# The opening of a two-block transformer kernel: condition weights on GpSimd's queue, token copies without a wait, first statistics in column groups

## The edit

The second group's four loads move from SyncE's queue to GpSimd's, behind the masks. VectorE no longer waits for the small vectors before it copies the tokens. The first norm's statistics are summed by `quarters_tensor` into four groups of 32 columns, which ScalarE copies and one more matmul adds up; the turns of the small vectors and ScalarE's sigmoid of the conditions come after the sums of the groups.

```diff
-        QUARTERED = ["hg_post_a", ...
+        QUARTERED = ["hg_pre", "hg_post_a", ...
@@ norm_scalar
-            between()
             if name in QUARTERED:
                 act.wait_ge(quarters_summed, QUARTERED.index(name) + 1)
-                act.wait_ge(normed, sq_base[name])
+                if norm_no[name]:
+                    act.wait_ge(normed, sq_base[name])
                 S.activation(root[:, at:at + n], stat(name, n), ACT.Copy).then_inc(quarters_kept, 1)
+            between()
             act.wait_ge(stat_summed, norm_no[name] + 1)
@@ quarters_tensor
-            pe.wait_ge(root_ready, norm_no[name])
+            if norm_no[name]:
+                pe.wait_ge(root_ready, norm_no[name])
@@ block.sync
-            for j in range(4):
-                sp.dma_start(ada1_mem[:, 2 * j:2 * j + 2, :], wk["ada_w"][0][:, 2 * j:2 * j + 2, 1024:2048]).then_inc(ada1_loaded[j], 16)
@@ block.tensor
+            quarters_tensor(pe, "hg_pre", lambda k: hT[:, k, :], T)
             pe.wait_ge(vec_loaded, 16 * N_VEC)
             ...
             mm.then_inc(vec_turned, 1)
-            norm_tensor(pe, "hg_pre", lambda k: hT[:, k, :], ones, T)
+            whole_tensor(pe, "hg_pre", T)
             pe.wait_ge(sil_ready, 1)
@@ block.vector
-            dve.wait_ge(vec_loaded, 16 * N_VEC)
@@ block.gpsimd
             pool.dma_start(masks_i, const["masks"]).then_inc(msk_loaded, 16)
+            for j in range(4):
+                pool.dma_start(ada1_mem[:, 2 * j:2 * j + 2, :], wk["ada_w"][0][:, 2 * j:2 * j + 2, 1024:2048]).then_inc(ada1_loaded[j], 16)
             move_pool(pool, 0)
```

More of the change, by code:

```diff
@@ L375, in x_part @@
             return XB[f"down{l}"] + (4 if part == "_b" and k >= 4 else 0) + k + 1
-        QUARTERED = ["hg_post_a", "mla_pre_a", "hg_post_b", "mix0_a", "mla_post", "mix0_b", "ffn0_a", "ffn0_b", "mix1_a", "mix1_b",
+        QUARTERED = ["hg_pre", "hg_post_a", "mla_pre_a", "hg_post_b", "mix0_a", "mla_post", "mix0_b", "ffn0_a", "ffn0_b", "mix1_a", "mix1_b",
                      "ffn1_a", "ffn1_b", "final_a"]
```

## The program it belongs to

```python
silu_c = jax.nn.silu(c)
silu_cc = jax.nn.silu(c_ctx)
x_lat, x_ctx = x, ctx
for i in range(DEPTH):
    mod_lat = (silu_c @ ada_w[i] + ada_b[i])[:, None, :]      # 1024 -> 3 * 1024
    mod_ctx = silu_cc @ ada_w[i] + ada_b[i]
    sh_l, sc_l, gt_l = jnp.split(mod_lat, 3, axis=-1)
    sh_c, sc_c, gt_c = jnp.split(mod_ctx, 3, axis=-1)
    h_lat = _rmsnorm(x_lat, norm_pre[i]) * (1.0 + sc_l) + sh_l
    h_ctx = _rmsnorm(x_ctx, norm_pre[i]) * (1.0 + sc_c) + sh_c
    ...                                                       # HGRN2 mixer: h @ hg_w_in, then the scan
```

## Where the time went without the edit

| | before |
|---|---|
| time, median of 3 runs | 2627.55 us (2625.5 to 2629.52) |
| the profiled execution's own time | 2627.0 us |
| its span | 2625.2 us |
| TensorE busy | 2517.3 us, 96% of the span |
| VectorE / ScalarE / GpSimd busy | 46% / 23% / 10% |
| load of the identity matrix (64 KB, GpSimd's queue) | issued at 1.26 us, 5.7 us to landing |
| load of the masks (448 KB, GpSimd's queue) | issued at 1.94 us, 7.4 us to landing |
| loads of the tokens (2 x 1,024 KB, SyncE's queue) | issued at 0.76 and 1.26 us, 5.1 and 9.1 us to landing |
| normed tiles (VectorE, L444) | 27.58 to 32.49 us |

### One profiled run, no edit

How to read it: one execution, slowest core, us unless ns; L and a number is a source line. 1 busy time by engine, 2 the same in 40 slices (tenths; PEclk the granted TensorE clock), 3 DMA queues, 4 the chain that set the end, 5 groups by cost and what they waited for, 6 DMA issues and landing times.

```text
span 2625.2 us, 33413 instructions
## 1 busy us (share of the span) xinstructions
PE 2517.3 (96%) x13400; PEld 1965.0 (75%) x13400; DVE 1199.5 (46%) x2083; ACT 605.6 (23%) x1202; POOL 258.0 (10%) x194
## 2 busy tenths in 40 slices
PE   7999999999999898899999999999999999999999
PEld 3687888878878576666786444678886587889998
DVE  2267585685775712254226111146665014115961
ACT  3132223232322112133224110021111013112211
POOL 0011111121111010000000000101210000003410
PEclk9999999999999998999999999999999999999999
DMA  9453343333424042212430122322333232254662
GB/s 352 157 177 128 112 144 112 133 144 117 149 96 145 2 143 77 79 40 56 125 97 17 48 80 64 97 64 82 96 102 89 66 80 65 81 178 135 170 174 68
DMA packets 320031, 284.83 MB, mean 108 GB/s; under 512 B 27650, under 2 KB 298634, under 8 KB 319546
## 3 DMA queue, kind: packets, MB, share of 16 engines
q1 hardware_dynamic: 318170, 279.08, 34.3%
q0 software_dynamic: 1280, 4.20, 0.4%
q10 hardware_dynamic: 479, 0.13, 0.0%
HBM read 280.24 MB, written 3.15 MB: 108 GB/s over the span
## 4 chain that ended last, share of the span: by engine, by line
PE 79%; DVE 12%; issue 7%; ACT 2%; DVEq 0%; POOL 0%; ACTq 0%; POOLq 0%
PE ps L1358 11%; PE ps L1287 9%; PE ps L721 9%; PE ps L1437 4%; PE ps L1425 4%; PE ps L781 4%; PE ps L1325 3%; PE ps L1299 3%; PE ps L819 3%; PE ps L905 2%; PE ps L976 2%; PE ps L925 2%; DVE arena L2316 2%; PE ps L1131 2%; PE ps L484 2%
## 5 line engine op out<-in xcount | busy, mean ns | idle before, releaser
L1287 PE MATMUL ps<-hT,ring_mem 128*128 128x512 f32 (+1 forms) x768 | 250.3, 486 | 0.0
L1287 PEld LDWEIGHTS ps<-hT,ring_mem 128*128 128x128 f32 x768 | 145.9, 190 | 101.3 <-issue 91.4
L721 PE MATMUL ps<-hT,ring_mem 128*128 128x256 f32 x672 | 164.2, 388 | 24.1 <-ACT arena L1592 16.3
L721 PE MATMUL ps<-xT,ring_mem 128*128 128x256 f32 x672 | 162.0, 384 | 7.2 <-DVE ring_mem L2013 7.2
L721 PEld LDWEIGHTS ps<-hT,ring_mem 128*128 128x128 f32 x672 | 127.7, 193 | 47.4 <-ACT arena L1592 19.1
L2247 DVE TENSOR_TENSOR arena<-ps,arena 128x512 f32<-128x512 f32 (+1 forms) x48 | 26.8, 558 | 291.3 <-PE ps L1299 291.3
L721 PEld LDWEIGHTS ps<-xT,ring_mem 128*128 128x128 f32 x672 | 129.6, 194 | 27.9 <-DVE ring_mem L2013 7.9
L1358 PE MATMUL ps<-hT,arena 128*128 128x256 f32 (+1 forms) x704 | 132.6, 333 | 6.9 <-ACT hT L505 6.9
L1358 PE MATMUL ps<-arena 128*128 128x256 f32 (+1 forms) x704 | 130.1, 328 | 0.0
L819 PE MATMUL ps<-arena,K_c 128*128 128x128 f32 x896 | 120.0, 288 | 8.5 <-ACT K_c L1629 8.4
L819 PEld LDWEIGHTS ps<-arena,K_c 128*128 128x128 f32 x896 | 116.4, 194 | 15.3 <-ACT K_c L1629 10.7
(11 more groups left out here) (307 smaller groups left out, 4324.0 us busy)
## 6 DMA issues: line engine op xcount, KB each, us to landing
ring_mem<-in_w_mod_dram SPq DMA_DIRECT2D x24, 2048.0 KB, 7.7
ring_mem<-in_w_up_dram SPq DMA_DIRECT2D x88, 512.0 KB, 5.2
ring_mem<-in_hg_w_in_dram SPq DMA_DIRECT2D x40, 1024.0 KB, 5.2
ring_mem<-in_w_in_dram SPq DMA_DIRECT2D x30, 1024.0 KB, 5.4
ring_mem<-in_w_down_dram SPq DMA_DIRECT2D x16, 1408.0 KB, 7.1
ring_mem<-in_ada_w_dram SPq DMA_DIRECT2D x8, 2048.0 KB, 7.7
ring_mem<-in_mla_w_in_dram SPq DMA_DIRECT2D x9, 1024.0 KB, 5.3
ring_mem<-in_hg_w_out_dram SPq DMA_DIRECT2D x8, 1024.0 KB, 12.1
```

What stands on the lines that cost most here:

```text
L721: mm = PE.matmul(dst, left[:, k, :], right[:, k, :], start=k == 0, stop=k == 3)
L1287: mm = PE.matmul(ps[:, j, 0:n], wj[:, k, m * 128:m * 128 + 128], hT[:, k, c0:T], start=k == 0, stop=k == 7)
```

## Measured

New time over old: 1.0016, so close to no change.

| | before | after |
|---|---|---|
| time, median of 22 runs each | 2628.28 us (2625.50 to 2629.85) | 2632.26 us (2630.23 to 2633.98) |
| ratio after to before, 95% interval | | 1.0016 [1.0009, 1.0022] |
| the profiled execution's own time | 2627.0 us | 2630.73 us |
| its span | 2625.2 us | 2628.9 us |
| first modulation (ScalarE) begins | 35.35 us | 41.29 us |

A forecast was written before the change was run, and what follows sets the result against it. The prediction took the opening as bounded by the loads: landing near 31.0 us plus 0.91, 3.66 and 1.40 us put the modulation at 37.0 us, 1.6 us later, so likeliest 2629.0 us, range 2625.0 to 2633.5 us.

The forecast's parts named there:

- Two queues share about equally and bring no more bytes: Opening loads: both weight groups share about equally and end together; their 8 MB cannot come much sooner, about 1 us at most.
- The first group's last strip lands near 31 us: Opening loads: sharing the traffic, both condition-weight groups end near 31 us; TensorE takes the first group first.
- Products behind it at 0.91 us for the last strip and 3.66 us for the other group: TensorE after the last landing: 0.91 us for the first group's last strip, then 3.66 us for the whole second group.
- The tail of 1.40 us from the last product to the modulation: End of the opening: 1.40 us from the second group's products to ScalarE's modulation, which the first projection waits for.
- The norm's part has slack and gains nothing: First norm: normed tiles were done 2.9 us before the modulation, so shortening the norm brings the end no gain.
- The rival that GpSimd's queue takes its half already from the tokens and pushes the first group to 35 us: Opening loads: the strongest way to a slower end, with the first group's last strip near 35 us and time 2633 us.
- the forecast's way to 2626 us: Opening loads: with under half for GpSimd's queue, the first group lands early, the second near 31.5 us; time about 2626 us.
- What is lost reaches the end almost whole: Whole kernel: TensorE is 96% busy over the span, so opening gains or losses should reach the end almost whole.
- the forecast 37.0 us: Start of the modulation: 31.0 + 0.91 + 3.66 + 1.40 = 37.0 us, 1.6 us later than before.

## Looking back

### Why the prediction was right, and where its sum was too small

The main cause of the measured 4.0 us: the two groups of condition weights (4 MB each, in four strips), which used to land one after the other on SyncE's queue, now share the traffic. The group that is multiplied first lands last, at 32.5 us, and the second group, whose products wait behind it, near 29.4 us. Before, one strip of products (1.07 us) stood behind the last landing; now one strip and the whole other group do. TensorE, which idled between the strips, does most of them at its low clock, and they take 7.37 us, from 32.52 to 39.89 us. With the loads put back on SyncE's queue the loss was gone (ratio 1.0000); with both groups on SyncE's queue, their strips alternating, it was there again (2632.33 us, ratio 1.0016), so the order of landing makes the loss, and a second queue is not needed for it. In the traces 3.50 of the 5.94 us by which ScalarE's modulation (the scaling and shifting of the tokens) is late stay at full clock; 2.44 us are the low clock.

- **Two queues share about equally and bring no more bytes: right, once both carry weights.** They took 51.8% and 50.9% of the engines from 20 to 23 us, and the traffic up to 33 us was 360 GB/s after and 359 GB/s before. The Trainium skill, "DMA: Bandwidth & Descriptors", section "Rules for kernel authors", says that spreading loads over several issuing engines does not add bandwidth; this case's traces agree. Earlier the sharing was unequal: from 11.25 to 15 us GpSimd's queue moved 0.85 MB and SyncE's 0.27 MB, so the groups did not end together, as forecast, but some 3 us apart.
- **The first group's last strip lands near 31 us: forecast 1.5 us too early.** It was multiplied from 32.52 us, hardly before the last strip of the kernel before (32.88 us). The forecast counted on GpSimd's earlier loads to fill a dip in the traffic and so to gain 1 us. They did fill it (381 instead of 164 GB/s from 9.4 to 11.25 us), but from 11.25 to 15 us, while small vectors shared with the weights, the traffic was 308 GB/s instead of 404, and the gain was lost again.
- **Products behind it at 0.91 us for the last strip and 3.66 us for the other group: the mis-sized term.** That is 4.57 us at full clock; they took 7.37 us. The granted clock from 33 to 38 us was 0.57 instead of 0.95. With extra matmuls in TensorE's waits, and nothing else changed, the clock stayed at 1.00, the same products took 5.02 us (32.42 to 37.44 us, with the turn of the first group's rows, some 0.4 us, between them, which the sum left out), and the modulation began at 38.85 us instead of 41.29 us. The median loss was 1.8 us instead of 4.0 us, though the intervals of the two ratios overlap. The forecast took its durations from rows at full clock. The Trainium skill, "TensorE: Matmul & The Clock Gate", section "HAM oscillation — how this bites in real kernels", describes work throttled to the low clock because TensorE waits for loads between short pieces; the trace agrees, with 1.07 us for the first strip and 1.94 us for the one behind 2.80 us of idle time.
- **The tail of 1.40 us from the last product to the modulation: right** (39.89 to 41.29 us).
- **The norm's part has slack and gains nothing: right.** With the loads put back on SyncE's queue and the norm's changes kept, the normed tiles came 1.1 us earlier and the time was 2628.70 us beside 2628.16 us, ratio 1.0000 [0.9991, 1.0009]. That run also shows that the loss comes from the moved loads.
- **The rival that GpSimd's queue takes its half already from the tokens and pushes the first group to 35 us: did not happen.** The tokens were turned from 11.42 us instead of 10.52 us, and the first group's last strip was multiplied from 32.52 us. Nor did that queue get less than half, which was the forecast's way to 2626 us. With all eight strips on SyncE's queue, alternating, the tokens came at 10.39 us and the time was still 2632.33 us, ratio 1.0016 [1.0007, 1.0025].
- **What is lost reaches the end almost whole: too simple.** The modulation began 5.94 us later, the projection behind the first condition half 5.03 us later, the span grew by 3.7 us. The first 0.9 us came back in the first projection, which ran at full clock after (7.94 us) and partly below it before (8.86 us). More came back far behind the opening: a later modulation of ScalarE (L505 before, L507 after) began 6.37 us late (1000.60 instead of 994.23 us), and at ScalarE's copies of L1735 only 3.86 us were left (1134.68 instead of 1130.82 us). From 900 to 1130 us the granted clock was 0.97 in place of 0.95. The late opening need not bring this: with the strips alternating on SyncE's queue the modulation began 5.49 us late, that clock was 0.95 as before, and the span grew by 5.3 us. What sets the clock of that stretch stays open. Nor do the medians follow the modulation closely: with the loads moved and nothing else changed it began at 41.31 us too, and the median was 2630.39 us.

So the mechanism and the direction were those of the forecast, but its sum was too small: the modulation began 4.3 us later than the forecast 37.0 us, 1.5 us of it from the landing and 2.8 us from the products. That the time of 2632.26 us still lies inside the range is in part luck: the modulation was 5.94 us late and the end only 4.0 us, and the forecast had not counted on anything coming back. In the traces it came back where the granted clock was higher after than before.

### What to carry to other kernels

Where the loads already fill the traffic, as here (360 GB/s up to 33 us after, 359 before), do not expect a second queue to bring them sooner; here it only changed which of them came first, and the earlier consumer paid. Keep the loads in the order in which the products need them, and count what stands behind the last landing. Cost products that run strip by strip behind loads at both clocks: the same 16 records took 1.07 us behind waits of 1.25 and 1.50 us in the kernel before, and 1.94 us behind 2.80 us in the kernel after.

### What the runs showed of the hardware

Two queues with work shared by packet here, not by byte: in the kernel after, from 11.25 to 15 us, GpSimd's queue moved 223 packets and 0.85 MB, SyncE's 224 packets and 0.27 MB, while SyncE's still had small vectors. The Trainium skill, "DMA: Bandwidth & Descriptors", section "Queues, rings and completion order", says that each DMA engine goes round its queues packet by packet; the counts agree. The small vectors came late: with the loads moved and nothing else changed, the small vectors' last landing released the token copies at 19.10 us instead of 12.30 us.

TensorE's granted clock fell after idle time between strips: in the kernel after it was 0.57 from 33 to 38 us, and with five extra matmuls in these waits it was 1.00.
